# Decoder step on eight cores: the opening loads of x moved to the sync queue, and two pieces of early work placed later

**Trace summary.** One profiled execution on the slowest core, in us unless ns is written; L12 is line 12 of the kernel. 1 busy time (PEld: TensorE's weight loads), 2 busy tenths in 40 slices (PEclk: granted clock), 3 DMA queues, 4 the chain that ended last, 5 costly groups with the idle time before them and its releaser, 6 DMA issues.

```text
span 880.0 us, 14518 instructions; the slowest of 8 cores (877.9 to 880.0 us)
## 1 busy us (share of the span) xinstructions
PE 859.0 (98%) x4857; PEld 444.5 (51%) x4857; DVE 438.2 (50%) x736; ACT 252.4 (29%) x507; POOL 131.8 (15%) x243
## 2 busy tenths in 40 slices
PE   6999999999999999999999999999999999999996
PEld 2444666654664665466644445444444444444443
DVE  4676777657326323532257766675641421231246
ACT  4564433223322223111145513332321011101123
POOL 6545222002001001000012001110210000000001
PEclk9999999999999999999999999999999999999999
DMA  8984693369839653935695994443972935352504
GB/s 206 227 145 71 95 139 63 86 123 185 138 90 174 144 95 87 154 51 75 104 206 142 204 208 66 67 67 48 144 111 38 155 63 89 58 92 49 96 25 167
DMA packets 57211, 100.02 MB, mean 114 GB/s; under 512 B 40866, under 2 KB 41378, under 8 KB 50100
## 3 DMA queue, kind: packets, MB, share of 16 engines
q0 software_dynamic: 10560, 65.80, 46.1%
q1 hardware_dynamic: 46580, 33.31, 15.2%
HBM read 138.02 MB, written 11.53 MB: 170 GB/s over the span
## 4 chain that ended last, share of the span: by engine, by line
PE 93%; DMA 3%; issue 1%; DVE 1%; ACT 1%; POOL 0%; DVEq 0%; ACTq 0%; POOLq 0%
PE ps L738 60%; PE ps L746 29%; DMA xres<-xp 2%; DMA ring<-w_f 1%; PE ps L754 1%; PE ps L874 0%; PE ps L836 0%; PE ps L910 0%; PE ps L911 0%; PE ps L897 0%; PE ps L825 0%; PE ps L1017 0%; PE ps L776 0%; PE ps L860 0%; ACT R L1028 0%
## 5 line engine op out<-in xcount | busy, mean ns | idle before, releaser
L738 PE MATMUL ps<-hT,ring 128*128 128x512 bf16 (+3 forms) x2720 | 502.7, 342 | 1.4 <-DMA ring<-w_f 1.2
L738 PEld LDWEIGHTS ps<-hT,ring 128*128 128x128 bf16 x2720 | 261.0, 98 | 225.5 <-issue 5.2
L746 PE MATMUL ps<-ring,R 128*128 128x512 bf16 (+1 forms) x968 | 209.2, 377 | 0.0
L1489 DVE TENSOR_TENSOR R<-ps,sgt 128x364 bf16<-128x364 f32 (+2 forms) x110 | 65.7, 598 | 233.7 <-PE ps L738 230.3
L746 PEld LDWEIGHTS ps<-ring,R 128*128 128x128 bf16 x968 | 94.3, 98 | 112.7 <-issue 1.2
L1200 ACT ACTIVATE sgt<-ps 128x364 f32<-128x364 f32 (+2 forms) x110 | 57.2, 522 | 305.1 <-PE ps L738 305.1
L1498 DVE TENSOR_TENSOR xres<-xres,ps 128x512 f32<-128x512 f32 (+1 forms) x97 | 65.7, 680 | 64.9 <-PE ps L746 64.7
L1168 ACT ACTIVATE sgt<-ps 128x364 f32<-128x364 f32 (+2 forms) x80 | 41.6, 520 | 90.1 <-PE ps L738 55.0
L1028 ACT ACTIVATE R<-xres 128x1024 bf16<-128x1024 f32 (+2 forms) x42 | 43.5, 1035 | 82.2 <-DVE xres L1446 41.0
L1586 POOL DMA_DIRECT2D ring<-w_f x34 | 18.9, 556 | 256.7 <-PE ps L738 171.4
L746 PE MATMUL ps<-ring,hT 128*128 128x512 bf16 x240 | 53.1, 379 | 1.7 <-ACT hT L1053 1.7
(11 more groups left out here) (151 smaller groups left out, 537.2 us busy)
## 6 DMA issues: line engine op xcount, KB each, us to landing
ring<-w_f POOLq DMA_DIRECT2D x30, 1024.0 KB, 12.9
ring<-w_a POOLq DMA_DIRECT2D x22, 1024.0 KB, 11.4
y_p<-xres SPq DMA_DIRECT2D x14, 512.0 KB, 2.7
xres<-xp POOLq DMA_DIRECT2D x8, 512.0 KB, 12.0
R<-xp SPq DMA_DIRECT2D x8, 512.0 KB, 14.7
xres<-xp SPq DMA_DIRECT2D x8, 512.0 KB, 33.3
ring<-w_f POOLq DMA_DIRECT2D x4, 768.0 KB, 12.2
R<-sgla SPq DMA_DIRECT2D x2, 1024.0 KB, 11.8
```

The lines of the kernel that those rows point to most:

```text
L738: ins = e.matmul(out, lhsT=wk(k), rhs=src[:, k, c0:c0 + n], start=(k == 0), stop=(k == K - 1))
L746: ins = e.matmul(out, lhsT=src[:, k, c0:c0 + r], rhs=rk(k), start=(k == 0), stop=(k == K - 1))
L1489: e.tensor_tensor(out=actb[:, f, c0:c0 + n], in0=ps('fu', *key)[:, 0:n], in1=sgt[si][:, 0:n], op=ALU.mult).then_inc(*up('act', 'act', *key))
```

**Starting point.**

- time, median of 3 (lowest, highest): 881.76 us (880.8, 954.68)
- profiled execution: time, span of the slowest core: 881.04 us, 880.0 us
- TensorE matmul busy: 859.0 us, 98%
- VectorE, ScalarE, GpSimd busy: 438.2, 252.4, 131.8 us
- share of the chain that ended last: PE, DMA: 93%, 3%
- granted TensorE clock, mean of the eight cores: 0.997 to 0.999
- DMA share and GB/s in 0 to 10, 10 to 20, 20 to 25 us: 0.72, 161; 1.03, 231; 1.01, 313

**Reference program.**

```python
h = rmsnorm(x, g_mix)
u, q, k, v, og, zr, ga, gb = split(h @ w_in)       # one input projection
a = pool_mix(u)                 # windows 2/4/8/16 over time, with state_pool as history
b = gla(q, k, v, log_sigmoid(zr @ w_gk_up + b_gk) / 16) * silu(og)   # 4 heads
x = x + (sigmoid(ga) * (a @ w_pool_proj) + sigmoid(gb) * (b @ w_gla_proj)) @ w_out
gate, up = split(rmsnorm(x, g_ffn) @ w_ffn_in)
x = x + (silu(gate) * up) @ w_ffn_out
y = rmsnorm(x, g_final)         # 2048 prompt rows and 64 sample rows per core
```

**Modification.** All eight units of x and the block S are requested on the sync queue in the `setup` step, S before the gain row `g_mix` and the identity; GpSimd requests only the quarters of slab 0 there, and slab 1 and the following loads at later units than before. `qeZ` is cleared on VectorE only where the `warm` matmuls read it; GpSimd clears the rest after the sample windows. The copies of the samples' `u` into their histories and the windows on them stand behind the second group of `u` of the prompt.

```diff
-    for u in ['S', 0, 1]:
-        add(('x', 0, u))
-    add(('slabq', 0))
-    add(('slabq', 1))
-    add(('x', 0, 2))
-    add(('slabq', 2))
     add(('setup',))
+    for i in range(4):
+        add(('slabq', i))
...
                 add(('n1s', i))
-                if i == 0:
-                    add(('x', 0, 3))
-                    add(('slabq', 3))
-                if i in (1, 2):
-                    add(('x', 0, 2 + 2 * i))
-                    add(('x', 0, 3 + 2 * i))
-                if i in (2, 5, 7):
+                if i in (5, 7, 8):
                     ring['limit'] += 1
                     send()
-                if i in (3, 4, 6):
-                    add(('consts', i))
+                if i in (7, 8):
+                    add(('consts', i - 7))
...
             for g in range(4):
                 add(('u', 0, 'S', g, ju))
-            for g in range(4):
-                add(('swin', g))
-            add(('wps',))
             for g in range(3):
                 add(('u', 0, 'A', g, ju))
                 add(('win', 0, 'A', g))
+                if g == 1:
+                    for k in range(4):
+                        add(('ux', k))
+                    for k in range(4):
+                        add(('swin', k))
+                    add(('wps',))
+                    add(('zeros',))
...
# ScalarE
-                    if g == 0:
-                        e.wait_ge(*at('d_hist'))
-                    e.activation(out=xe[g][:, :, 15:19], in_=ps('u', p, blk, g)[:, 0:NS]...)
+            elif what == 'ux':
+                g = s[1]
+                if g == 0:
+                    e.wait_ge(*at('d_hist'))
+                e.activation(out=xe[g][:, :, 15:19], in_=ps('u', 0, 'S', g)[:, 0:NS]...)
# VectorE
-                e.memset(qeZ[:, :, :], 0.0).then_inc(*up('init', 'qz'))
+                e.memset(qeZ[:, 0, 0:512], 0.0).then_inc(*up('init', 'qz'))
...
                     if (p, blk) == (0, 'S'):
-                        e.wait_ge(*at('qz'))
+                        e.wait_ge(*at('qzr', 0))
+                        e.wait_ge(*at('qzr', 1))
# GpSimd
-            if what == 'x' and s[1] == 0:
-                ...                      # the loads of x
+            if what == 'zeros':
+                e.memset(qeZ[:, 0, 512:MC], 0.0).then_inc(*up('zeros', 'qzr', 0))
+                e.memset(qeZ[:, 1:4, :], 0.0).then_inc(*up('zeros', 'qzr', 1))
...
             elif what == 'consts':
-                if s[1] == 3:
+                if s[1] == 0:
                     e.dma_start(out=cs[:, 128:C_NB], in_=cst[:, 128:C_NB])...
-                elif s[1] == 4:
                     e.dma_start(out=gfin_bc[:, 0:608], in_=hist[:, 0, :])...
                     e.dma_start(out=gffn_bc[:, 0:608], in_=hist[:, 1, :])...
                     e.dma_start(out=wz[:, :], in_=w_z[:, :])...
# sync engine
             if what == 'setup':
+                e.dma_start(out=xres[0:SR, 8, :], in_=xm[:, :])...
                 for i in range(2):
                     e.dma_start(out=gmix_bc[...], in_=g_mix[...])...
                 e.dma_start(out=cs[:, 0:128], in_=cst[:, 0:128])...
+                for u in range(8):
+                    e.dma_start(out=xres[:, u, :], in_=xp[u * 128:u * 128 + 128, :])...
```

More of the change, by code:

```diff
@@ L1059, in scalar_engine @@
                     e.activation(out=Eb[:, g, 15:31], in_=ps('u', p, blk, g)[:, NS:SR], func=AF.Copy).then_inc(*up('u_out', 'uM', g))
-                    if g == 0:
-                        e.wait_ge(*at('d_hist'))
-                    e.activation(out=xe[g][:, :, 15:19], in_=ps('u', p, blk, g)[:, 0:NS].rearrange("p (s t) -> p s t", s=16),
-                                 func=AF.Copy).then_inc(*up('u_out', 'uE', p, blk, g))
                     continue
@@ L1077, in scalar_engine @@
                     e.activation(out=Ehist[:, g, :], in_=Eb[:, g, 1040:1055], func=AF.Copy).then_inc(*up('u_out', 'uT', p, g))
+            elif what == 'ux':
+                g = s[1]
+                if g == 0:
+                    e.wait_ge(*at('d_hist'))
+                e.activation(out=xe[g][:, :, 15:19], in_=ps('u', 0, 'S', g)[:, 0:NS].rearrange("p (s t) -> p s t", s=16),
+                             func=AF.Copy).then_inc(*up('u_out', 'uE', 0, 'S', g))
             elif what == 'v':
@@ L1704, in sync_engine @@
             if what == 'setup':
+                e.dma_start(out=xres[0:SR, 8, :], in_=xm[:, :]).then_inc(*up('d_xS', 'x', 0, 'S', by=16))
                 for i in range(2):
@@ L1708, in sync_engine @@
                 e.dma_start(out=cs[:, 0:128], in_=cst[:, 0:128]).then_inc(*up('d_id', 'd_id', by=16))
+                for u in range(8):
+                    e.dma_start(out=xres[:, u, :], in_=xp[u * 128:u * 128 + 128, :]).then_inc(*up(f'd_xa{u}', 'x', 0, u, by=16))
             elif what == 'x' and s[1] == 1:
```

**Predicted.** TensorE was taken to bound the kernel from about 9.4 us on. Waits removed, 3.07 us at most, less 0.8 gave about 2.2 us sooner, lasting to the end: 879.4 us, range 877.2 to 882.0.

**After the run.** The edit cost 0.68% of the run time.

The changed kernel took 887.16 us (median; 886.86 to 888.49) against 881.45 us before: ratio 1.0068, 95% interval 1.0056 to 1.0080, so 0.7% slower.

A forecast was written before the change was run, and what follows sets the result against it.

The forecast's parts named there:

- Both waits should go: Opening stage: earlier requests for x remove TensorE's waits of 1.32 us (first full unit) and 1.75 us (fifth), 3.07 us at most.
- The second wait: Opening, at 25.47 us: the fifth unit's load holds ScalarE 2.90 us, TensorE stands 1.75 us; claimed to go.
- Sending slab 1 later: Opening stage: slab 1 is requested later while all of x comes first; no cost for it in the sum.
- 3.07 - 0.8: Opening stage: both waits removed less the gain row's delay, given as about 2.2 us sooner at 38 us.
- the rivals: Experiments' other explanations: x blocks crowding one queue, small loads behind block S, late slabs or later work; no chances given.
- The gain row: Opening: requested behind the sample block on the same queue, it delays the first transposes by an estimated 0.4 to 1 us.
- The shorter zeroing: Opening, VectorE: gives nothing, as the 3.74 us memset ended before VectorE's first scaling was ready.
- the histories behind two slabs: Pooling stage: late histories hold ScalarE, then TensorE for 2 us or more; with the late gain row, 883 us.

**Why the prediction was wrong.**

**The main cause.** The time rose by 5.7 us (881.45 to 887.16 us) because in the opening DMA time is the limit, and asking for all of x and all four quarters of slab 0 side by side on two queues makes the pieces that are needed first arrive later. ScalarE got the first full unit of x at 12.89 us instead of 8.96 us (12.40 to 13.19 us over the eight cores, 8.41 to 8.96 us before) and the second at 16.63 us instead of 10.84 us; TensorE was 5.5 us late at its first matmuls with slab 0 and 5.3 us late at slab 1, and as it is full from there the delay stays to the end. With only the requests of x and slab 0 put back into one queue in order of need, and the rest of the change kept, the kernel took 883.77 us against 882.25 us before on the same chip: ratio 1.0025 (1.0000 to 1.0051) instead of 1.0068 (1.0056 to 1.0080). So most of the loss, about 0.4 of 0.7%, is made by those requests.

**"Both waits should go": the step that failed.** The prediction counted two waits for x, 1.32 and 1.75 us, as removed by asking earlier. A request made earlier brings data earlier only where DMA has time to spare, and it had little: its share stood at 1.08 in 7.5 to 10 us and 1.03 in 10 to 20 us of the kernel before, and only in 5 to 7.5 us was there room, at 0.63. The prediction did not use these figures. The second wait, that of the fifth unit, did go. The first grew from 1.32 to 2.61 us, a new one of 1.45 us stood behind it, and the start before both was 2.65 us later. Sending slab 1 later was counted as free, too: GpSimd's five late issues cost TensorE 0.83 us before the last transposes, so that about half of the 1.75 us was given back. (The sum was also a little generous: 3.07 - 0.8 is 2.27 us, and 879.4 us lies 2.4 us under the time before.)

**How the DMA time was spent.** In the first 12 us after the change the casting quarters took 48.3% of the engines' time for 0.66 MB, x and the small loads 31.4% for 1.11 MB: 8.8 and 3.4 us of all engines per MB that lands. An estimate from these: four quarters of 256 KB and nine blocks of x (eight of 512 KB, one of 320 KB) are about 9 + 15 = 24 us of DMA work; over 0 to 28 us the two queues in fact took 8.6 and 14.0 us, and DMA indeed fell idle (0.07 of its time) at 25 to 30 us. So what an earlier request can change here is mainly the order. The kernel before asked in order of need on one queue; the change let the quarters take time from the first units, and, once the quarters were asked for later, the later units took it from the quarters. The Trainium skill, in "DMA: Bandwidth & Descriptors", section "Queues, rings and completion order", says that each DMA engine takes turns between the queues that have work for it, a packet at a time; by that rule the second queue opens a second place at the front. The trace agrees: from 4 to 12 us, with work on both queues, each took 331 packets.

**What tells this from the rivals.** With only the quarters requested later, the first unit was there at 9.33 us, but TensorE then waited 4.8 us for quarters and the kernel was as slow (ratio 1.0068); its first transposes still came 1.7 us late, by the gain row. With units 2 to 7 of x requested only after unit 1 had landed, the first unit still came at 14.52 us (1.0052), so the later blocks of x do not hold up the first ones. With quarters late and also units 3 to 7 held back, the wait for quarters vanished (1.0045, with an interval that overlaps the first). With the gain row and the identity asked for first, the block S was late in their stead (1.0056). With slab 1 and the constants requested as early as before, ScalarE waited 2.57 and 1.10 us for the last units of x and nothing was gained (1.0095; the runs without a long stop on one core, which the opening does not explain, took 886.79 to 888.73 us against 883.27 us before).

**The gain row, estimated at 0.4 to 1 us.** This term was named and mis-sized. Its matmuls started at 4.60 us instead of 2.99 us, and the identity, asked for behind it, was not counted: VectorE, which cast it at 5.88 us before, now stood 7.76 us for it until 9.65 us, and that wait held the copy of the gain row and the scaling behind it. The first transposes came at 12.10 us instead of 9.45 us, 2.65 us late. With the quarters out of the way the gain row's matmuls still started at 4.72 us and the first transposes came at 11.15 us, so about 1.7 us of this is the gain row's place behind the block S; the rest came with the late identity.

**The queue itself is not slower.** With the quarters out of the way the shortest load of x on the sync queue took 6.5 us from request to landing, and the first full unit took 6.53 us on GpSimd's queue before (over the eight cores 5.7 to 7.4 and 6.0 to 6.5 us). The Trainium skill's "DMA: Bandwidth & Descriptors", section "Issuing engine by pattern", calls the sync and ScalarE path generally faster than GpSimd's; for these 512 KB blocks no such difference shows here.

**What was right.** The shorter zeroing gave nothing that any run shows; the wait that came of the fifth unit of x went (the matmuls at 29.60 us had no idle time before them, 1.75 us before); the histories got later (2.19 us of ScalarE's time instead of 0.68 us) and cost TensorE little, 0.47 us at the gate weight on the profiled core. The way to the slower side that the prediction named, the histories behind two slabs, was not the one that came.

**What stays open.** With x and slab 0 requested as before, 0.25% remains, with an interval that reaches to nothing. The trace shows waits of 0.82 to 1.39 us before the last transposes on seven of eight cores and of up to 1.3 us before the gate matmuls on six, which the kernel before does not have; that they make up the rest was not tested. Putting the requests back undid two things together, the second queue and the asking for everything at once. Everything asked for at once on GpSimd's queue alone was not run, so how much of the loss each of the two makes stays open.

**What to carry to other kernels.**

Look at the DMA share before counting an earlier request as a gain: at 1.0 a request can only be moved ahead of another, and the sum to do is which piece the next engine waits for. On a full DMA a second queue was not extra bandwidth here: the queues took turns, and the order was out of the program's hands. Keep what is needed first in one queue in order of need, and hold back what is needed late. Put a small load that gates a chain, such as an identity or a gain row, among the pieces to be ordered: it can be late by microseconds for a few KB. And look at what else the engine that issues a load has to do: 2.8 us of issues in front of a small step cost TensorE 0.83 us here.

**What the runs showed of the hardware that was not expected.**

Loads that cast from f32 to bf16 cost DMA more per byte that lands than plain ones: 8.8 against 3.4 us of all engines per MB in the first 12 us after the change, when both queues were at work. Where each had the engines to itself the difference was smaller: slab 1 took 6.8 us per MB (101.4% of 30 to 34 us for 0.60 MB), and x, with the quarters requested later, 4.0 us (90.2% of 3 to 10 us for 1.57 MB). As a cast reads twice what it lands, that is 3.4 us per MB read, so per byte read the cast is not dearer.

The main instruction of GpSimd's inverse root took 0.57 us for every unit before, and up to 1.36 us after the change, where it ran beside VectorE's scaling of another unit. The instructions of that line over the first 40 us, after and then before (line, engine, operation, count: shortest, median, longest in ns, first and last start):

```profile
L1553 POOL TENSOR_TENSOR stat<-stat,negh x9: 567/569/1361, 9.0 to 37.4; 128x1 f32<-128x1 f32 x8, 80x1 f32<-80x1 f32 x1
```

```profile
L1556 POOL TENSOR_TENSOR stat<-stat,negh x9: 568/573/574, 7.4 to 32.1; 128x1 f32<-128x1 f32 x8, 80x1 f32<-80x1 f32 x1
```

In the timeline after, three roots of 1.35 to 1.36 us start (25.14, 26.95, 32.90 us) 0.36 us after a scaling of 1.28 us on VectorE and end 0.43 to 0.44 us after it; before, no scaling ran beside this instruction. The Trainium skill, in "SBUF — State Buffer", section "SBUF: two separate sides", says that a VectorE instruction with two inputs in SBUF, as the scaling is, and a GpSimd instruction that reads SBUF contend for a shared port pair, and that the loser stands until the other's instruction has ended; the trace agrees.

With x and slab 0 requested as before, the granted clock of one core read 0.58 on average in 26 to 30 us, so for most of the stretch the lower of its two levels (1.2 instead of 2.4 GHz), after TensorE had been busy for 1.88 of 4.00 us, and eight matmuls took 3.21 us there instead of 1.89 us:

```profile
22.00:26.00 4.00, 1.88 (x14) 0.85 (x12) 3.08 (x4) 1.94 (x3) 0.69 (x3) 1.00 0.93 319
26.00:30.00 4.00, 3.73 (x15) 1.83 (x16) 1.70 (x2) 3.11 (x6) 2.49 (x6) 0.58 0.31 65
```

So the work behind a wait can cost a second time, in the clock. Whether the wait brought the clock down is not shown: in the kernel before, core 4 was also busy for 1.88 of 4.00 us from 22 to 26 us, and its clock stayed at 1.00.
